# Prompt and sample tokens in separate matmuls: two passes of 288 columns become passes of 512, 128 and 64

**Profiler page.** The page is one execution under the profiler, slowest core; times in us unless marked ns, Lnnn a source line. Parts: engine busy times, 40 slices in busy tenths (PEclk is TensorE's granted clock), DMA queues, the critical chain, the costliest instruction groups (busy, mean ns, idle before and its releaser), DMA issues. The chain is left out here.

```text
span 3898.0 us, 54890 instructions
## 1 busy us (share of the span) xinstructions
PE 3359.5 (86%) x23532; PEld 3253.3 (83%) x23532; DVE 1814.6 (47%) x1919; ACT 939.0 (24%) x1134; POOL 1116.6 (29%) x466
## 2 busy tenths in 40 slices
PE   7999899999999997899999996999266666689896
PEld 7988899999999997899899996999255555589896
DVE  1210000387777781577688983000576777421203
ACT  1001111232322222222121221211333443321221
POOL 0012333333333333232333422332031213223231
PEclk9999999999999998999999997999567666799998
DMA  5348888676775675566767531331333423444223
GB/s 182 138 176 303 301 308 307 209 274 248 289 296 219 257 263 187 182 234 247 282 263 289 196 131 58 111 108 58 102 95 102 134 83 102 134 143 134 93 66 124
DMA packets 248473, 723.64 MB, mean 186 GB/s; under 512 B 27423, under 2 KB 155159, under 8 KB 201751
## 3 DMA queue, kind: packets, MB, share of 16 engines
q1 hardware_dynamic: 178762, 476.11, 35.1%
q0 software_dynamic: 5248, 174.60, 11.4%
q10 hardware_dynamic: 64256, 69.82, 5.2%
HBM read 635.64 MB, written 259.40 MB: 230 GB/s over the span
## 5 line engine op out<-in xcount | busy, mean ns | idle before, releaser
L624 PE MATMUL acc<-hH,w_hi 128*128 128x288 f32 x5152 | 1549.6, 301 | 68.4 <-POOL w_lo L425 68.3
L625 PE MATMUL acc<-hL,w_hi 128*128 128x288 f32 x5152 | 1528.9, 297 | 0.0
L626 PE MATMUL acc<-hH,w_lo 128*128 128x288 f32 x5152 | 1528.6, 297 | 0.0
L425 POOL TENSOR_TENSOR w_lo<-w_raw,w_hi 128x2048 fp32r<-128x2048 f32 x161 | 768.7, 4775 | 1879.8 <-ACT w_hi L462 1879.7
L624 PEld LDWEIGHTS acc<-hH,w_hi 128*128 128x128 f32 x5152 | 977.0, 190 | 77.2 <-POOL w_lo L425 65.5
L625 PEld LDWEIGHTS acc<-hL,w_hi 128*128 128x128 f32 x5152 | 976.9, 190 | 1.2
L626 PEld LDWEIGHTS acc<-hH,w_lo 128*128 128x128 f32 x5152 | 975.3, 189 | 0.7
L783 DVE TENSOR_TENSOR side<-side 128x2048 f32<-128x2048 f32 x96 | 294.1, 3063 | 301.9 <-DMA side<-in_keys_t 300.0
L499 ACT ACTIVATE ev<-acc 128x576 f32<-128x576 f32 x161 | 104.7, 650 | 1128.4 <-PE acc L626 1126.8
L462 ACT ACTIVATE w_hi<-w_raw 128x2048 fp32r<-128x2048 f32 x161 | 306.7, 1906 | 258.3 <-DMA w_raw<-in_w_in_t 156.9
L812 DVE TENSOR_TENSOR side<-side 128x2048 f32<-128x2048 f32 x96 | 306.3, 3191 | 122.9 <-DMA side<-in_vals_t 120.7
(11 more groups left out here) (242 smaller groups left out, 3114.4 us busy)
## 6 DMA issues: line engine op xcount, KB each, us to landing
w_raw<-in_w_in_t SPq DMA_DIRECT2D x160, 1024.0 KB, 7.4
out_s_kv<-in_cache_a_w POOLq DMA_DIRECT2D x80, 1632.0 KB, 9.7
side<-in_keys_t SPq DMA_DIRECT2D x52, 1024.0 KB, 8.9
side<-in_vals_t SPq DMA_DIRECT2D x52, 1024.0 KB, 9.0
w_raw<-in_w_ada_t SPq DMA_DIRECT2D x48, 1024.0 KB, 4.9
out_s_kv<-in_cache_a_w POOLq DMA_DIRECT2D x24, 1344.0 KB, 8.8
projT<-ev ACTq DMA_DIRECT2D x88, 288.0 KB, 3.4
w_rawo<-in_w_o_b SPq DMA_DIRECT2D x8, 2048.0 KB, 10.1
```

The lines of the kernel that those rows point to most:

```text
L425: nc.gpsimd.tensor_tensor(wl[:, u % 2, :, 0:cols], raw[:, s % 3, :, 0:cols], wh[:, u % 2, :, 0:cols].bitcast(F32), ALU.subtract).then_inc( ...
L624: nc.tensor.matmul(out, wh[:, c, k, 0:cols], hH[:, k, sl], start=(k == 0), stop=False)
L625: nc.tensor.matmul(out, wh[:, c, k, 0:cols], hL[:, k, sl], start=False, stop=False)
L626: mm = nc.tensor.matmul(out, wl[:, c, k, 0:cols], hH[:, k, sl], start=False, stop=(k == KT - 1))
```

**Timings so far.**

| what | before |
|---|---|
| median of 3 runs | 3881.25 us |
| the profiled execution, its span | 3899.78 us, 3898.0 us |
| matmuls of each of the lines L624, L625, L626 | 5152, so 15456 in all |
| a matmul of these lines by its record | 301, 297 and 297 ns |
| stretch 228 to 2780 us: TensorE busy, VectorE busy | 2348.19 us, 1236.02 us of 2552 |
| mean granted clock in this stretch, and in 1000 to 1400 us | 0.96, 0.99 |
| w_lo by GpSimd (L425) | 161 times, 4775 ns |

**Task.**

```python
D_MODEL, SEQ, DEC_BATCH, DEC_SEQ = 2048, 512, 8, 8
...
h = _rmsnorm(x, g_pre) * (1 + scale[:, None]) + shift[:, None]
proj = h @ w_in                                   # all in float32
q, k, v, z_a, z_b, xbc, dt_raw, r_a, r_b = jnp.split(proj, cuts, axis=-1)
```

**Modification.** The tokens are split as 512 and 64 instead of 288 and 288. `hX` holds for each k tile the prompt's high part (512), the sample's high part and its low part side by side (`pair`, 128), and the prompt's low part (512). Per k tile five matmuls replace six: three of 512 columns, one of 128 with the high weights (both parts of the sample at once), and one of 64 with the low weights. The two sums of the sample, which land beside each other in PSUM, are added by VectorE (`add_samples`) after ScalarE's copy, which is now two instructions. The store and TensorE's next use of that accumulator wait for this addition, and one wait of SyncE on the sample's rows is set for an earlier row.

```diff
-                out = acc[c][0:cols, half, 0:HALF]
-                sl = slice(half * HALF, (half + 1) * HALF)
-                for k in range(KT):
-                    nc.tensor.matmul(out, wh[:, c, k, 0:cols], hH[:, k, sl], start=(k == 0), stop=False)
-                    nc.tensor.matmul(out, wh[:, c, k, 0:cols], hL[:, k, sl], start=False, stop=False)
-                    mm = nc.tensor.matmul(out, wl[:, c, k, 0:cols], hH[:, k, sl], start=False, stop=(k == KT - 1))
+                        pe.wait_ge(smp_a, u - 1)
+                out, outs = acc[c][0:cols, 0, :], acc[c][0:cols, 1, 0:2 * SAMP]
+                for k in range(half * KT // 2, (half + 1) * KT // 2):
+                    first, last = k == 0, k == KT - 1
+                    nc.tensor.matmul(out, wh[:, c, k, 0:cols], hH[:, k, :], start=first, stop=False)
+                    nc.tensor.matmul(outs, wh[:, c, k, 0:cols], pair[:, k, :], start=first, stop=False)
+                    nc.tensor.matmul(out, wh[:, c, k, 0:cols], hL[:, k, :], start=False, stop=False)
+                    nc.tensor.matmul(outs[:, 0:SAMP], wl[:, c, k, 0:cols], pair[:, k, 0:SAMP], start=False, stop=last)
+                    mm = nc.tensor.matmul(out, wl[:, c, k, 0:cols], hH[:, k, :], start=False, stop=last)
...
-                nc.scalar.activation(ev[0:cols, c, :].rearrange("p (a n) -> p a n", a=2),
-                                     acc[c][0:cols, :, 0:HALF], ACT.Copy).then_inc(evac, 1)
+                nc.scalar.activation(ev[0:cols, c, 0:SEQ], acc[c][0:cols, 0, :], ACT.Copy).then_inc(evac, 1)
+                nc.scalar.activation(ev[0:cols, c, SEQ:TOK], acc[c][0:cols, 1, 0:SAMP], ACT.Copy).then_inc(smp_e, 1)
                 if TO_PROJ[u]:
                     act.wait_ge(evac, u + 1)
+                    act.wait_ge(smp_a, u + 1)
...
+            def add_samples(u):
+                c, cols = u % 2, unit_cols(u)[1]
+                dve.wait_ge(smp_e, u + 1)
+                TT(ev[0:cols, c, SEQ:TOK], ev[0:cols, c, SEQ:TOK], acc[c][0:cols, 1, SAMP:2 * SAMP], ALU.add).then_inc(smp_a, 1)
+
             for half in range(2 * NU1):
+                if half % 2 == 0 and half:
+                    add_samples(half // 2 - 1)
```

More of the change, by code:

```diff
@@ L168, in phase_front @@
         m = Mem(nc, ctx)
-        hH, hL = per["hH"], per["hL"]
+        hX = per["hX"]
+        hH, pair, hL = hX[:, :, 0:SEQ], hX[:, :, SEQ:SEQ + 2 * SAMP], hX[:, :, SEQ + 2 * SAMP:2 * TOK]
         raw = m.sb("w_raw", [P, 3, KT, P])
@@ L220, in phase_front @@
         hi, lo, used, evac = m.sem("hi_done"), m.sem("lo_done"), m.sem("mm_done"), m.sem("evac_done")
+        smp_e, smp_a = m.sem("smp_evac"), m.sem("smp_added")
         stored = [m.sem(f"stored{i}") for i in range(2)]
@@ L337, in decode_loads @@
                 if half == NEWK0 - 1:
-                    sp.wait_ge(smp_out, LAST_OUT[HEADS0 + 7 * H - 2])
+                    sp.wait_ge(smp_out, LAST_OUT[HEADS0 + 7 * H - 5])
                     sp.wait_ge(kd_mul, NGR)
@@ L453, in _ @@
                 act.wait_ge(h_f, k + 1)
-                nc.scalar.activation(hH[:, k, :], hF[:, k % 2, :], ACT.Copy).then_inc(h_hi, 1)
+                nc.scalar.activation(hX[:, k, 0:TOK], hF[:, k % 2, :], ACT.Copy).then_inc(h_hi, 1)
             def high(u):
@@ L639, in sample_rows @@
             def sample_rows(u):
-                pe.wait_ge(evac, u + 1)
+                pe.wait_ge(smp_a, u + 1)
                 if u:
@@ L687, in fold_halves @@
                 mm.then_inc(fold_t, 1)
-            pe.wait_ge(h_lo, KT)
+            pe.wait_ge(h_lo, 2 * KT)
             for u in range(NU1):
@@ L731, in low @@
                 dve.wait_ge(h_hi, k + 1)
-                TT(hL[:, k, :], hF[:, k % 2, :], hH[:, k, :].bitcast(F32), ALU.subtract).then_inc(h_lo, 1)
+                TT(hL[:, k, :], hF[:, k % 2, 0:SEQ], hH[:, k, :].bitcast(F32), ALU.subtract).then_inc(h_lo, 1)
+                TT(pair[:, k, SAMP:], hF[:, k % 2, SEQ:TOK], pair[:, k, 0:SAMP].bitcast(F32), ALU.subtract).then_inc(h_lo, 1)
             def normed(k):
@@ L935, in _ @@
                     gated()
+            add_samples(NU1 - 1)
 NORM_ORDER = [[], [], [], [], [0, 1], [2, 3], [4, 5], [6, 7], [8], [9], [10], [11], [12], [13], [14], [15]]
@@ L1914, in build @@
             e = Mem(nc, early)
-            per["hH"] = e.sb("hH", [P, KT, TOK], F32R)
-            per["hL"] = e.sb("hL", [P, KT, TOK], F32R)
+            per["hX"] = e.sb("hX", [P, KT, 2 * TOK], F32R)
             phase_front(nc, A, S, per)
```

**Forecast.** The prediction took TensorE's matmul stream as the bound: 260 us more for the stream, less an estimated 75 us of shrinking waits, little for copy and addition, net about 190 us more. It forecast 4070 us, between 3970 and 4230 us.

**After the run.** Slower: a run takes 8.1% more time than it did.

The changed kernel takes 4204.98 us (median of 4 runs, 4199.6 to 4206.34) against 3888.11 us for the kernel before, measured beside it: a ratio of 1.0813, 95% interval 1.0779 to 1.0847, or 317 us more. The profiled execution spans 4197.8 us, 299.8 us more than the 3898.0 us of before. All of that lies in the projection: from the first to the last of its matmuls it takes 2744.2 us instead of 2444.8 us, and what follows it about 1179 us instead of 1177 us.

A forecast was written before the change was run, and what follows sets the result against it.

The forecast's parts named there:

- What bounds the kernel: Where the change acts, TensorE sets the time: from 228 to 2780 us it is busy for 2348 of 2552 us.
- short matmuls cost the load of the next weights: In the projection's k tiles, matmuls of 128 or 64 columns cost about 110 ns each, the time of an fp32r weight load.
- The size of the stream: Per k tile on TensorE, 3 x 227 + 2 x 110 = 901 ns against 800 ns; over 2576 k tiles 260 us more.
- The waits that were to shrink: TensorE's waits of 59.8, 38.1 and 36.3 us for GpSimd and VectorE shrink by an estimated 75 us with longer units.
- The extra copy and the addition of the sample lie beside TensorE and cost little.: The added copy and the addition of the sample's sums run beside TensorE and cost little; no figure was given.
- The sum: For the whole kernel, about 190 us more net, 4070 us; chances: faster 0.10, same 0.04, slower 0.86.
- a short operand that streams slowly: On TensorE, a short fp32r operand could stream slower than a column a cycle; the range reaches up for it, no chance given.
- The other side: Loads hide behind long matmuls: short ones cost 53 + 13 and 27 + 13 ns, a k tile 787 ns, kernel about 3850 us.

**Why the prediction was right in its main step and low in its sum.**

- **What bounds the kernel.** The prediction took the TensorE stream of the projection as what sets the time. This held: the whole difference of the two profiled executions, 300 us, lies between the first and the last of the projection's matmuls.
- **The main cause: short matmuls cost the load of the next weights.** The prediction put a matmul of 128 or 64 columns at about 110 ns alike, because the weights of the matmul behind it take that long to load and are loaded again for each matmul. This was right, and it is the main cause of the slower kernel: a k tile, the matmuls on one slice of 128 of the contracted dimension, takes 0.915 us instead of 0.80 us, 296 us over the projection. A short matmul's slot, from the start of the load of the weights behind it to the start of the load after that, is 0.11 us for 128 and for 64 columns alike. With 192 columns in both it stays at 0.11 us and the kernel at 4212 us; with half the weight columns in the 512-column matmuls behind the short ones it falls to 0.06 us and the k tile to 0.81 us; with half the weight columns in the short ones themselves nothing changes (4200 us). The Trainium skill, in "TensorE: Matmul & The Clock Gate", section "LDWEIGHTS (loading the stationary operand)", gives a load as the number of weight columns divided by 1.2, in ns. By that, 128 columns take 107 ns and 64 take 53 ns; the slots in the traces, 0.11 and 0.06 us, agree.
- **The size of the stream.** The prediction had 901 ns for a k tile against 800 ns before, and 260 us in all. The trace shows 915 ns. The short slots are 0.11 us as predicted; what remains for the three wide ones is (915 - 2 x 110) / 3 = 232 ns each instead of 227 ns, and no run shows where these 5 ns come from. This term was undersized by 36 us: it is 115 ns x 2576 = 296 us.
- **The waits that were to shrink.** The prediction took off 75 us, as a longer unit gives GpSimd and VectorE more time. In the changed kernel TensorE's idle time in the projection fell only from 142 to 112 us: the wait for the low weights stayed at 60 us from 300 us on. The reason as such was sound: with ScalarE's store moved behind the next high weights, and so without its wait for VectorE in front of them, the idle time fell to 43.5 us, 98 us less than before the change. The step that failed is the next one, which gave this back.
- **"The extra copy and the addition of the sample lie beside TensorE and cost little."** This step was wrong. The addition takes 214 ns, but ScalarE waits for it in front of a unit's store, and in its program that stands ahead of the high weights of the unit after the next; VectorE comes to the addition only after its grain of the sample's attention, which waits for a DMA. That DMA is issued only when GpSimd has finished the low weights, which it makes from the high ones, so the waits form a ring: in one unit it took 20.75 us, where TensorE's own work was 18.1 us. With the store alone moved behind those weights the kernel took 4089 us instead of 4205, so this wait cost about 116 us. In the projection 68 us of it are TensorE's idle time (111.6 us less 43.5) and 42 us are slower matmuls, at a mean granted clock of 0.97 instead of 0.99. The kernel before, with its old matmuls and this dependence alone, lost 166 us.
- **The sum.** The changed kernel is 317 us slower. With the store moved behind the high weights the ratio to the kernel before is 1.0477, some 185 us: the stream's 296 us less what the shorter waits save. The wait on VectorE adds 116 us by the medians, or 131 us by the difference of the two ratios (1.0813 - 1.0477). The prediction's 190 us (its own terms give 260 - 75 = 185) lie near the first part by two errors that nearly cancel: the stream cost 36 us more than it said, and without the wait on VectorE the waits would have given back more than its 75 us, 98 us in idle time alone. The second part it put at nothing, so 4070 us fell 135 us short. That the time lies within the stated range of 3970 to 4230 us is luck: the range reached up for a short operand that streams slowly, which the 192 columns rule out.
- **The other side.** The way to a faster kernel was that the loads hide behind the long matmuls after all, with the short ones at 66 and 40 ns. They do not: two loads in a k tile show as slots of 0.11 us, and the 0.23 us of a wide matmul in front hide one load and lend no time to the one after it.

**What to carry to other kernels.**

Price a stream of matmuls by the larger of two times for each: its own columns (here 0.23 us for 512), and the load of the weights of the one behind it (here 0.11 us for 128 weight columns). With equal columns in total, equal pieces that each cover a load (here 288, 0.80 us for a k tile) beat long and short ones (512, 128, 64, 0.915 us). An instruction of 0.2 us on an idle engine is not free if another engine waits for it in program order ahead of what feeds the bottleneck: look at what stands behind the wait in that engine's program, and put the wait after it. If two engines so become coupled, ask whether a ring closes through the transfers whose start one of them sets off.

**What the runs showed that I had not expected.**

With the store moved, 68 us less idle time of TensorE gained 110 us in the projection, as the same matmuls ran 42 us faster at a mean granted clock of 0.99 instead of 0.97. Behind one wait of 2.60 us the next three k tiles took 4.4 us instead of 2.75.

And the two losses may not simply add. With ScalarE's wait in place, halving the loads that show was worth 124 us by the medians and 139 us by the ratios, and with the store moved 167 and 160 us. The traces show why that could be: TensorE's waits for the low weights were 125.6 us in the first case and 45.4 us in the second. Given the intervals of the ratios, the runs leave the size of the difference open.
